# Attention scores: one key tile for both key groups, and matmuls over 64 rows each

**Profile.** The page is one execution under the profiler, slowest core; times in us unless marked ns, Lnnn a source line. Parts: engine busy times, 40 slices in busy tenths (PEclk is TensorE's granted clock), DMA queues, the critical chain, the costliest instruction groups (busy, mean ns, idle before and its releaser), DMA issues.

```text
span 651.8 us, 18763 instructions; the slowest of 8 cores (645.2 to 651.8 us)
## 1 busy us (share of the span) xinstructions
PE 589.0 (90%) x4999; PEld 357.0 (55%) x4999; DVE 506.3 (78%) x1000; ACT 382.9 (59%) x650; POOL 202.5 (31%) x261
## 2 busy tenths in 40 slices
PE   0597839988899999999999999999999999999983
PEld 0465526645556655555666655555555556665531
DVE  1799948646688888788887888888988788887774
ACT  4688857774456655555556565665665655564431
POOL 2755423122223223222233232232322232222231
PEclk9999969999899999999999999999999999999988
DMA  8999997842446655646445556575454455434232
GB/s 188 339 312 340 325 317 250 267 112 66 98 104 132 135 137 138 171 116 147 130 131 130 132 130 136 125 154 162 121 149 133 131 132 130 122 81 99 60 97 98
DMA packets 122216, 102.25 MB, mean 157 GB/s; under 512 B 101376, under 2 KB 101760, under 8 KB 122112
## 3 DMA queue, kind: packets, MB, share of 16 engines
q1 hardware_dynamic: 122112, 101.06, 57.2%
HBM read 59.88 MB, written 16.78 MB: 118 GB/s over the span
## 4 chain that ended last, share of the span: by engine, by line
PE 77%; DMA 6%; DVE 5%; issue 4%; ACT 3%; POOL 3%; SPq 1%; DVEq 0%; POOLq 0%; ACTq 0%
PE ps L709 35%; PE ps L1030 16%; PE ps L715 10%; PE ps L875 4%; PE ps L908 2%; DMA wstage<-w_o 2%; DMA fg_rep_s<-fg_rep 2%; DMA dkt<-dk_pre 2%; PE ps L950 2%; SPq L500 1%; PE ps L996 1%; PE ps L894 1%; PE ps L936 1%; PE ps L992 1%; POOL tb L663 1%
## 5 line engine op out<-in xcount | busy, mean ns | idle before, releaser
L709 PE MATMUL ps<-Wa,hT 128*128 128x512 bf16 (+2 forms) x1032 | 165.5, 314 | 4.2 <-DVE hT L515 2.6
L709 PEld LDWEIGHTS ps<-Wa,hT 128*128 128x128 bf16 x1032 | 87.8, 99 | 60.9 <-issue 4.9
L1030 PE MATMUL ps<-Wo,mixT 128*128 128x512 bf16 x512 | 118.7, 386 | 1.4 <-DVE mixT L515 1.4
L709 PE MATMUL ps<-Wb,hT 128*128 128x512 bf16 x512 | 115.7, 379 | 0.6 <-ACT sqk L782 0.6
L884 POOL TENSOR_SCALAR_AFFINE_SELECT PT<-PT 128x1024 bf16<-128x1024 bf16 x63 | 76.7, 1224 | 49.7 <-ACT PT L878 49.6
L1030 PEld LDWEIGHTS ps<-Wo,mixT 128*128 128x128 bf16 x512 | 49.5, 99 | 56.6 <-issue 5.4
L1003 POOL TENSOR_TENSOR gns<-gns,neghalf 128x4 f32<-128x4 f32 x32 | 33.6, 1049 | 145.6 <-DVE gns L1001 119.4
L709 PEld LDWEIGHTS ps<-Wb,hT 128*128 128x128 bf16 x512 | 48.6, 98 | 54.3 <-issue 1.4
L878 ACT ACTIVATE PT<-ps,negC 128x1024 bf16<-128x1024 f32 x64 | 70.7, 1111 | 12.7 <-PE ps L715 11.6
L681 ACT ACTIVATE junk<-xs 128x1025 bf16<-128x1025 f32 x64 | 67.7, 1057 | 9.7 <-DMA xs<-x_all 7.9
L1039 ACT ACTIVATE junk<-yy 128x1025 bf16<-128x1025 f32 x32 | 34.0, 1063 | 59.9 <-DVE yy L1034 25.3
(11 more groups left out here) (127 smaller groups left out, 931.1 us busy)
## 6 DMA issues: line engine op xcount, KB each, us to landing
xs<-x_all SPq DMA_DIRECT2D x64, 512.0 KB, 8.2
out<-yy SPq DMA_DIRECT2D x31, 512.0 KB, 3.3
wstage<-w_r SPq DMA_DIRECT2D x16, 640.0 KB, 13.7
tb<-tabs SPq DMA_DIRECT2D x32, 256.0 KB, 4.4
wstage<-w_o SPq DMA_DIRECT2D x8, 512.0 KB, 6.8
wstage<-w_k SPq DMA_DIRECT2D x2, 512.0 KB, 5.9
gate<-cs_pre SPq DMA_DIRECT2D x2, 512.0 KB, 13.1
fg_rep_s<-fg_rep SPq DMA_DIRECT2D x1, 512.0 KB, 13.1
```

What stands on the lines that cost most here:

```text
L709: S.add("pe", lambda e, kb=kb: e.matmul(bank[:, c0:c0 + n], lhsT=hT[c % 2][:, kb * 128:(kb + 1) * 128], rhs=W[:, kb, w0:w0 + n], start=(kb ...
L1030: S.add("pe", lambda e, kb=kb, bank=bank, half=half: e.matmul(bank[:, 0:512], lhsT=mixT[s2][:, kb * 128:(kb + 1) * 128], rhs=Wo[:, kb, hal ...
```

**Old kernel.**

| | us |
|---|---|
| time, median of 3 runs (lowest to highest) | 655.32 (654.82 to 656.1) |
| profiled execution: its own time, which the trace has as the slowest core's span | 651.8 |
| spans of its 8 cores | 645.2 to 651.8 |
| TensorE matmul busy | 589.0 (90%) |
| VectorE busy | 506.3 (78%) |
| ScalarE busy | 382.9 (59%) |
| GpSimd busy | 202.5 (31%) |
| score matmuls (line 875), 128 of them, busy | 34.3 |

**Computes.**

```python
q = q.reshape(B, N, ATT_BLOCK, ATT_KV_HEADS, G, ATT_HEAD_DIM)   # blocks of 128, 2 key heads, 4 queries each, 64
kk, vv = with_prev(k), with_prev(v)                              # keys of the block before and of this block
s = jnp.einsum('bnqhgd,bnkhd->bnhgqk', q, kk).astype(jnp.float32) * scale
...
p = jax.nn.softmax(jnp.concatenate([s, sink], axis=-1), axis=-1)[..., :-1]
o = jnp.einsum('bnhgqk,bnkhd->bnqhgd', p.astype(v.dtype), vv)
```

**Modification.** Each of the four key slots becomes one tile of 128 x 128 with group 0 in rows 0 to 63 and group 1 in rows 64 to 127, which is how the projection leaves them in PSUM. One copy takes all 128 rows out of PSUM where two copies took 64 each, and the memsets that set the zeros go. The score matmul of group g takes rows 64 g to 64 g + 63 of both the key tile and `aqT`, so it contracts 64 rows. The masks' matmul of the very first block still contracts 128. Outputs, banks and what follows are as they were.

```diff
--- before.py
+++ after.py
@@ -421,8 +421,7 @@
     hT, b_hT = slots("hT", 2, [128, D], BF16)
     aqT, b_aqT = slots("aqT", 2, [128, 512], BF16)
     NKV = 4
-    kTa = [[sb(f"kTa{i}_{g}", [128, 128], BF16) for g in range(2)] for i in range(NKV)]
-    b_kTa = [Buf(f"kTa{i}") for i in range(NKV)]
+    kTa, b_kTa = slots("kTa", NKV, [128, 128], BF16)
     Vaug, b_Vaug = slots("Vaug", NKV, [128, 2, 65], BF16)
     rotu, b_rotu = slots("rotu", 1, [128, 512], F32)
     rotw, b_rotw = slots("rotw", 1, [128, 512], F32)
@@ -554,8 +553,6 @@
         S.add(eng, lambda e, t=t, val=val: e.memset(t[:], val), writes=[buf])
 
     for i in range(NKV):
-        for g in range(2):
-            memset_all(kTa[i][g], 0.0, b_kTa[i])
         memset_all(Vaug[i], 2.0, b_Vaug[i])
     S.add("pool", lambda e: e.memset(qkp_all[:], 0.0), writes=b_qk)
     for t, b in zip(xs + yy, b_xs + b_yy):
@@ -719,9 +716,7 @@
 
     def ev_kv(c, bank, bb):
         sk = c % NKV
-        for g in range(2):
-            S.add(cp(kTa[sk][g][g * 64:(g + 1) * 64, :], bank[g * 64:(g + 1) * 64, 0:128]),
-                  reads=[bb], writes=[b_kTa[sk]])
+        S.add(cp(kTa[sk][:], bank[:, 0:128]), reads=[bb], writes=[b_kTa[sk]])
         S.add(cp(Vaug[sk][:, :, 0:64], bank[:, 128:256].rearrange("p (g d) -> p g d", g=2)),
               reads=[bb], writes=[b_Vaug[sk]])
 
@@ -873,7 +868,8 @@
                                                                    rhs=masks[:], start=True, stop=False),
                           reads=[b_const, b_constB], writes=[bb[g]])
                 S.add("pe", lambda e, bank=bank, sk=sk, g=g, first=first: e.matmul(
-                    bank[:, g * 512:(g + 1) * 512], lhsT=kTa[sk][g][:], rhs=aqT[s2][:], start=(not first), stop=True),
+                    bank[:, g * 512:(g + 1) * 512], lhsT=kTa[sk][g * 64:(g + 1) * 64, :], rhs=aqT[s2][g * 64:(g + 1) * 64, :],
+                    start=(not first), stop=True),
                     reads=[b_kTa[sk], b_aqT[s2]], writes=[bb[g]])
             S.add("act", lambda e, blk=blk, bank=bank: e.activation(out=PT[s2][blk][:], in_=bank, func=AF.Exp,
                                                                     bias=negC[s2][:, 0:1], scale=ATT_SCALE),
```

**After the run.** Run time went down by 0.68%.

The changed kernel takes 651.32 us (median; 655.71 us before, both measured again side by side). The ratio is 0.9932 with a 95% interval of 0.9906 to 0.9958: faster by about 4.4 us, half of what was forecast. The time lies inside the range.

A forecast was written before the change was run, and what follows sets the result against it. The prediction took TensorE to bound the main stretch: 13.9 us saved by pairs side by side, less 5.2 us for exposed tails, leaves 8.7 us, so likeliest 646.5 us, range 639.5 to 656.5.

The forecast's parts named there:

- The change between full and half rows: Before and after a chunk's four score matmuls: one exposed matmul tail of 0.162 us per chunk, 5.2 us lost in all.
- TensorE sets the pace: Main stretch, 180 to 600 us: TensorE busy 418.58 of 420 us at full granted clock; VectorE and ScalarE have slack.
- each pair takes one slot: Score matmuls: the two groups stream side by side, saving 0.43 us per chunk, 13.9 us over 32 chunks.
- The forecast's own rival: Score matmuls: pairs run one after the other and both mode changes expose a tail, 10.4 us more, 665.7 us; slower 0.15.
- copies, memsets and their order: Key-tile evictions halved, eight memsets gone, on engines with slack; TensorE waited for copies only twice, 1.4 us each; counted nothing.

**Why the prediction was right in kind and half wrong in size.**

The forecast was 646.5 us, nearly 9 us faster; the kernel became 4.4 us faster (0.9932, 0.9906 to 0.9958), to 651.32 us. The mechanism of the gain was right. Two steps failed. The change between full and half rows was counted as one exposed tail per chunk, 5.2 us in all, and measured 6.7 us. And the start of the main chunks and the waits for PSUM banks were put at nothing; in the profiled executions they took about 3.1 and 0.7 us.

**That TensorE sets the pace was right.** In the main stretch of the changed kernel it is busy 415.8 of 420 us, and the steady period, from one chunk's first score matmul to the next one's, fell by 0.219 us: 0.427 from the pairs, less 0.208 for the changes of height.

**That each pair takes one slot was right.** The forecast put 13.9 us on it. With both groups' matmuls in the same half of the rows, where they follow each other one slot at a time, the steady period is 15.766 us; with the halves split it is 15.339. The difference, 0.427 us per chunk or 13.7 us over 32, is the main cause of the measured gain: the two matmuls of a pair start 4 ns apart. The Trainium skill's page "TensorE: Matmul & The Clock Gate", section "Part 3: Packing small matmuls — row/col tiling", gives about 4 ns between the starts of neighbouring tiles; the trace agrees, with 3 to 4 ns.

**The change of height was mis-sized.** The forecast counted one exposed tail of a matmul per chunk, 0.162 us, 5.2 us in all. It is paid twice per chunk, before and after the scores, at about 0.1 us each: with half-row matmuls that do not overlap, the period is 0.208 us longer than with full-row ones in the same order, 6.7 us over 32 chunks. Putting the two pairs apart, with two more changes per chunk, lengthened the period by 0.21 us again. The tail was the wrong row to size it by. The forecast's own rival had counted both changes; taken together with the pairs, that would have made 13.9 - 10.4 = 3.5 us, near the 4.4 measured, but by luck: too much for a change, and nothing for the start. What the trace shows is that the first weight load behind a change is not made ahead: it starts 4 ns before its matmul, while a load of the same height starts a slot, 0.216 us, ahead. The time lost before the matmul, 0.093 to 0.096 us, is about that of one load (92 to 98 ns), and the first slot behind a change is 11 ns longer; whether it is this load, or the array that must empty first, no run tells apart. The Trainium skill's page "TensorEngine Tiling (Array Packing)", section "Tiling Modes", says that changing the mode drains the engine; the trace agrees that it costs, with 0.1 us a change.

So the steady chunks are worth 13.7 - 6.7 = 7.0 us, not 8.7.

**What was counted as nothing took the rest.** The first three of the main chunks' periods took 55.1 us instead of 52.7 (medians of the cores), where 0.7 us less was due. There TensorE pauses for 1 to 2.5 us at a time for other engines, in both kernels, and behind some of these pauses it runs for a stretch of 3.4 us at half the granted clock, 1.2 of 2.4 GHz; a period with such a stretch is about 1.5 us longer (17.35 against 15.72 us on two cores of the kernel before). The changed kernel's profile had more of them there, 8.5 us per core between 110 and 185 us, against 5.1 (medians). What brings them about stays open. With full rows in these three chunks alone the periods took 54.0 us, with the slow stretch also on cores whose scores there were full-row; with half rows in the order of before they took 53.8, and with full rows in the new order 53.6, each in one execution whose cores lie up to 4 us apart. So this loss, about 3 us against what was due, has a place and a mechanism, but its cause stays open. It may also be smaller in other executions: over all those behind the ratios, the granted clock of the whole kernel (median of the cores) was 0.981 with the change and 0.983 in the kernel before (measured beside the experiments), a difference of 1.3 us in 647 as an estimate; nor does that clock follow the height of the rows, with 0.980 for full rows in the new order.

A smaller part, 0.7 us, is waits: the second pair wants its banks up to 0.42 us earlier than before, and five of the 25 middle periods are late by 1.4 us in all, against 0.7 in the kernel before and nothing with full rows in the new order. The end gave a little more than its share: the time behind the last scores fell from 28.4 to 27.6 us.

**That copies, memsets and their order count nothing was right as far as the runs can tell.** The forecast said that TensorE waited for the copies twice, 1.4 us each time; that was misread, as those are waits of one copy for the other, and TensorE's score matmuls waited for none. With the new order and a single copy but full rows, the kernel took 656.22 us, ratio 1.0004 (0.9973 to 1.0034), so an effect of 2 us either way could hide. With half rows in the order of before it took 650.48 us and had the same steady period as the changed kernel.

**The rival in the forecast**, pairs one after the other and both changes paid, 665.7 us, is the kernel with both groups in one half of the rows: it took 662.25 us. In the changed kernel its condition, that pairs do not overlap, did not hold.

**What to carry to other kernels.**

Two matmuls over 64 rows each, in the two halves of the array and with different PSUM banks, took one slot between them: 0.21 us saved per pair at 512 columns. Each passage between full-row and half-row matmuls cost 0.1 us, so one pair alone between full-row neighbours pays nothing (with the pairs apart the period was 15.55 us, against 15.56 with full rows); gather as many pairs as possible between two changes. And count the gain from the steady period alone with care: stages where the engine pauses, and waits for banks that are asked for earlier, take their share back.

**What the runs showed of the hardware.**

- A change between full-row and half-row matmuls costs about 0.1 us in either direction: 0.093 to 0.096 us before the first matmul behind it, and 11 ns in that matmul's slot (0.208 us for two changes). The first weight load behind it starts only with its matmul, 0.305 to 0.307 us after the last matmul of the other height began.
- Two half-row matmuls in different halves start 3 to 4 ns apart and share a slot; in the same half they follow at 0.216 us like full ones. The first slot of 512 columns behind a change was 0.227 us.
- At the start of the main chunks, 1 to 2.5 us pauses of TensorE were followed by 3.4 us stretches at 1.2 GHz, on some cores and not on others of one run; each made its period 1.4 to 1.6 us longer. Windows (length, busy time of PE, PEld, DVE, ACT and POOL, granted clock, DMA share, GB/s) of core 2 of the kernel before, second and third period:

```profile
147.20:163.55 16.35, 14.08 (x118) 9.20 (x119) 10.85 (x25) 7.82 (x13) 4.01 (x4) 0.90 0.19 40
163.55:179.27 15.72, 15.71 (x134) 9.19 (x135) 10.46 (x24) 6.85 (x12) 3.48 (x3) 1.00 0.44 102
```

Core 3 of the same run, the same periods, with the slow stretch in the third instead of the second, and that stretch by itself (a granted clock of 0.50), behind a pause of 2.4 us that began at 164.6:

```profile
152.14:167.02 14.88, 12.46 (x118) 7.73 (x119) 10.64 (x25) 7.62 (x13) 4.01 (x4) 1.00 0.23 52
167.02:184.37 17.35, 17.34 (x134) 10.87 (x135) 10.46 (x24) 6.87 (x12) 3.48 (x3) 0.90 0.38 92
...
168.40:171.80 3.40, 3.40 (x36) 3.40 (x34) 0.69 (x1) 1.50 (x2) 2.27 (x2) 0.50 0.28 57
```
